# Two transformer blocks on one core: the seams between stages taken by halves of the tokens, and the last norm's row factor applied on the way out of PSUM

### What is the reference?

```python
# first block: layer 0 short convolution, layer 1 dilated attention
h = rms_norm(x, norm_g[i]) * (1 + scale) + shift        # scale, shift, gate = silu(c) @ w_mod + b_mod
y = short_conv_mixer(h, ...) if i == 0 else dilated_mixer(h, ..., cos, sin)
x = x + gate * y
...
x = rms_norm(x, final_g)                                 # the first block's own last norm
# second block
h = rmsnorm(x, g_mix) * (1 + sc_m) + sh_m
x = x + gt_m * dsa_mixer(h, ...)                         # latent attention over the top 256 keys
h = rmsnorm(x, g_ffn) * (1 + sc_f) + sh_f
x = x + gt_f * conv_ffn(h, ...)
return rmsnorm(x, g_final)
```

### Which lines change?

- The last two output blocks of a stage (`last_pair`) go by halves: both blocks for the first half of the tokens, then both for the second, in between whose matmuls the first half's sums, root and spread are put.
- The first two products of the next stage (`first_pair`) go by halves too, interleaved with the norm of the first half and then of the second; their evictions come afterwards (`evict_pair`).
- The third rope weight stands ahead of the first two modulation blocks in the list of items; the rope tables are loaded right after the last output product of the convolution, ahead of the parking of `x`.
- The norm of `x` that closes the first block (`first_norm`) follows the first two products of the latent stage instead of preceding them.
- At the end, `x` times the gain is written by ScalarE (`x_g`) as each output block is done; it is turned, and the rows are multiplied by the row factor as they leave PSUM (VectorE and ScalarE, half a row each).

```diff
@@ weight_items
         if hd == 0:
-            items += ropes[:2] + mods[:2]
-        for n in range(2 if hd == 0 else 0, 2 * G_RATES):
-            items += [ropes[n], mods[n]]
+            items += ropes[:3] + mods[:2] + [ropes[3]] + mods[2:4] + [ropes[4], mods[4], ropes[5], mods[5]]
+        else:
+            for n in range(2 * G_RATES):
+                items += [ropes[n], mods[n]]
@@ Plan
+    def norm_sums(self, tag, h):
+        self.token_sums(tag, 0, h)
+        if tag == "dil":
+            self.token_sums(tag, 1, h, "second_sum")
+        self.add("root", tag, 0, h, D)
+        if tag == "dil":
+            self.add("second_root", tag, h)
+
+    def norm_spread(self, tag, h):
+        return self.spread(tag, 2 if tag == "dil" else 0, h, ("xn", tag, h, KD - 1))
+
+    def last_pair(self, ring, source, tag):
+        blocks = [self.take_block() for _ in range(2)]
+        self.load_all()
+        kt, rooms = self.items[blocks[0]].kt, {}
+        for j, n in enumerate(blocks):
+            rooms[j] = self.take(ring, *self.read_by("out", (tag, KD - 2 + j), 0))
+            self.add("mul", n, 0, 0, kt, rooms[j], source)
+        for j, n in enumerate(blocks):
+            self.add("out", tag, KD - 2 + j, n, 0, rooms[j])
+            self.after_product("out", (tag, KD - 2 + j), 0)
+        room = None
+        for at in range(2 * kt + 1):
+            j, k = divmod(at, kt)
+            if at == 4:
+                self.norm_sums(tag, 0)
+            if tag != "ffn3" and at == min(2 * kt, 12 if tag == "dil" else 10):
+                room = self.norm_spread(tag, 0)
+            if at == 2 * kt:
+                break
+            if k == 0:
+                rooms[j] = self.take(ring, *self.read_by("out", (tag, KD - 2 + j), 1))
+            self.add("mul", blocks[j], 1, k, k + 1, rooms[j], source)
+            if at == kt - 1:
+                self.slot_free[self.slot[blocks[0]]] = ("product", blocks[0], 1)
+                if tag != "ffn3":
+                    self.hand_on()
+                    self.load_all()
+                self.add("out", tag, KD - 2, blocks[0], 1, rooms[0])
+                self.after_product("out", (tag, KD - 2), 1)
+        self.slot_free[self.slot[blocks[1]]] = ("product", blocks[1], 1)
+        return blocks[1], rooms[1], room
+
+    def first_pair(self, ring, tag, left, gain_col, shift_col):
+        src, which, (n_out, room_out, room) = ("h", tag), 2 if tag == "dil" else 0, left
+        steps = self.norm_steps(tag, 0, gain_col, shift_col, which, room)
+        for k in range(3):
+            steps[k]()
+        self.add("out", tag, KD - 1, n_out, 1, room_out)
+        steps[3]()
+        self.after_product("out", (tag, KD - 1), 1)
+        self.hand_on()
+        self.load_all()
+        blocks = [self.take_block() for _ in range(2)]
...
+        steps[4]()
+        mul(blocks[0], 0, 0, 4)
+        self.norm_sums(tag, 1)
+        steps[5]()
+        steps[6]()
+        mul(blocks[1], 0, 0, 4)
+        room = self.norm_spread(tag, 1)
+        steps[7]()
+        steps[8]()
+        for n in blocks:
+            mul(n, 0, 4, KD)
+        for step in self.norm_steps(tag, 1, gain_col, shift_col, which, room):
+            step()
+        for k in (0, 4):
+            for n in blocks:
+                mul(n, 1, k, k + 4)
+        return blocks, rooms
@@ end
+        self.add("out", "ffn3", KD - 1, n, 1, room)
+        self.after_product("out", ("ffn3", KD - 1), 1)
+        for i in range(3):
+            for u in range(2):
+                turn(i, u)
+            self.add("store", i)
+        self.norm_sums("ffn3", 1)
+        for i in range(3, NT):
...
@@ vector
-                elif kind == "last_norm":
...
                 elif kind == "turn_out":
                     i, u, room = a
                     if u == 0:
+                        q.wait_ge(*at("inverse_root", "ffn3", 0, i // 4))
                         q.wait_ge(*at("out_turned", i, u))
-                        e.tensor_copy(o_rows[:, i, 0:HALF], bank_of(room)).then_inc(*up("o_rows_v", i))
+                        e.tensor_scalar(o_rows[:, i, 0:HALF], bank_of(room), factor[:, 0, i:i + 1], None, ALU.mult).then_inc(*up("o_rows_v", i))
@@ scalar, norm_high
+                    if tag in ("dil", "lat"):
+                        q.wait_ge(*at("product", out_items[tag], h))
@@ scalar
+                elif kind == "x_g":
+                    d, h = a
+                    q.wait_ge(*at("x_out", "ffn3", d, h))
+                    e.activation(x_g[:, d, half_of(h)], x[:, d, half_of(h)], ACT.Copy, scale=par("g_final_2", d)).then_inc(*up("x_g", d, h))
@@ sync
-                elif kind == "enter_dilated":
+                elif kind == "load_rope":
                     q.wait_ge(*at("product", out_items["conv1"], 1))
-                    q.wait_ge(*at("h_lo_v", "conv1", 1, KD - 2))
-                    q.wait_ge(*at("h_lo_g", "conv1", 1, KD - 1))
-                    e.dma_start(x_park, x[:, :, :]).then_inc(*landed("park", "dil"))
                     e.dma_start(cos[:, :], ins["rope_cos"]).then_inc(*landed("in_tables", 0))
...
+                elif kind == "enter_dilated":
+                    q.wait_ge(*at("x_out", "conv1", KD - 1, 1))
+                    e.dma_start(x_park, x[:, :, :]).then_inc(*landed("park", "dil"))
```

More of the change, by code:

```diff
@@ L472, in product_pair, with evict_pair @@
                 self.add("mul", n, h, kt - 1 if late else 0, kt, rooms[h, n], source)
+        self.evict_pair(blocks, roles, rooms)
+    def evict_pair(self, blocks, roles, rooms):
         for n in blocks:
@@ L485, in product_pair, with load_all @@
             self.look_ahead()
+    def load_all(self):
+        while self.load_next():
+            pass
+    def norm_sums(self, tag, h):
[38 more added lines that the diff above has]
+        return blocks[1], rooms[1], room
@@ new lines, in first_pair, with mul @@
+    def first_pair(self, ring, tag, left, gain_col, shift_col):
[9 more added lines that the diff above has]
+        blocks = [self.take_block() for _ in range(2)]
+        rooms = {}
+        def mul(n, h, k0, k1):
+            if k0 == 0:
+                rooms[h, n] = self.take(ring, *self.first_read_by(tag, blocks.index(n), h))
+            self.add("mul", n, h, k0, k1, rooms[h, n], src)
+        steps[4]()
[15 more added lines that the diff above has]
+        return blocks, rooms
@@ L487, in read_by, with first_read_by @@
+    def first_read_by(self, tag, j, h):
+        role, key = {"conv1": ("rope", (0, j)), "dil": ("lat_c", (j,)), "lat": (("ffn_u", "ffn_v")[j], (0,))}[tag]
+        return self.read_by(role, key, h)
     def read_by(self, role, key, h):
@@ L497, in after_product @@
                 self.square(tag, which, h, d, scaled)
+            if tag == "ffn3":
+                self.add("x_g", d, h)
         if role == "lat_c":
@@ L528, in spread, with norm_steps, step @@
         return room
[L530 to L547, removed]
+    def norm_steps(self, tag, h, gain_col, shift_col, which, room):
+        tiles = {}
+        def step(k):
+            if k < KD:
+                tiles[k], after = self.wide("h_lo_g" if k % 2 else "h_lo_v", tag, h, k)
+                self.add("norm_high", tag, h, k, gain_col, shift_col, which, room, tiles[k], after)
+            if k:
+                self.add("norm_low", tag, h, k - 1, shift_col, tiles[k - 1])
+        return [lambda k=k: step(k) for k in range(KD + 1)]
     def finish_sum(self):
@@ L604, in conv @@
         for h in range(NH):
-            self.norm_half("x", h, 0, 0, 0, self.x_rooms[h])
+            for step in self.norm_steps("x", h, 0, 0, 0, self.x_rooms[h]):
+                step()
         self.add("conv_edges")
@@ L628, in conv @@
             self.finish_sum()
-            for d in range(KD):
+            for d in range(KD if g == 0 else KD - 2):
                 self.product(ring, ("y", g), "out", f"conv{g}", d)
         self.add("gain", KD, 4 * KD, "norm_g", KD)
+        self.add("leave_conv")
+        self.left = self.last_pair(ring, ("y", 1), "conv1")
     def dilated(self):
@@ L635, in dilated @@
         o_banks = self.ring([(6, 7)])
[L636 to L641, removed]
+        self.add("load_rope")
+        opened = self.first_pair(self.all_rooms, "conv1", self.left, KD, 3 * KD)
         self.add("enter_dilated")
@@ L708, in dilated @@
                 if gi == 0:
-                    self.product_pair(wide_banks, src, [("rope", (0, n)) for n in range(2)], False)
+                    self.evict_pair(opened[0], [("rope", (0, n)) for n in range(2)], opened[1])
                     enter(0)
                     self.turn = 8
-                    modulation(6 * KD)
-                    modulation(6 * KD + 1)
                     continue
@@ L718, in dilated @@
                     self.product(banks, src, "rope", gi, n)
-                    modulation(6 * KD + 6 * hd + 2 * g + n)
+                    for c in (2 * g + n,) if hd else ((), (), (0, 1), (2, 3), (4,), (5,))[2 * g + n]:
```

(55 more changed lines are left out.)

### What does the profiler show before the change?

The page is one execution under the profiler, slowest core; times in us unless marked ns, Lnnn a source line. Parts: engine busy times, 40 slices in busy tenths (PEclk is TensorE's granted clock), DMA queues, the critical chain, the costliest instruction groups (busy, mean ns, idle before and its releaser), DMA issues.

```text
span 3078.5 us, 33756 instructions
## 1 busy us (share of the span) xinstructions
PE 2826.4 (92%) x13053; PEld 2274.7 (74%) x13053; DVE 1421.9 (46%) x2742; ACT 1107.7 (36%) x2075; POOL 991.5 (32%) x669
## 2 busy tenths in 40 slices
PE   5999999599999999999979998678898999999998
PEld 4777877488787887888867755446686888888886
DVE  5444444446454464453544467979524211212224
ACT  5111112344344433443443557854524212122122
POOL 2222232354434344343422444231223323233231
PEclk7999999899999999999989998899999999999998
DMA  5332332322222222222221220000111111111111
GB/s 201 89 82 69 83 96 62 106 70 69 57 65 61 57 69 57 57 69 57 62 77 41 73 60 14 8 1 1 62 48 35 42 55 52 45 55 37 55 40 68
DMA packets 302777, 185.22 MB, mean 60 GB/s; under 512 B 11742, under 2 KB 296986, under 8 KB 301338
## 3 DMA queue, kind: packets, MB, share of 16 engines
q1 hardware_dynamic: 301466, 178.88, 19.9%
q10 hardware_dynamic: 1152, 4.19, 0.4%
HBM read 169.77 MB, written 13.28 MB: 59 GB/s over the span
## 4 chain that ended last, share of the span: by engine, by line
PE 76%; DVE 11%; issue 3%; POOL 3%; ACT 3%; DMA 2%; SPq 1%; DVEq 0%; POOLq 0%; ACTq 0%
PE psum L1289 64%; PE psum L1405 3%; PE psum L1354 2%; DVE top_t L1872 2%; DVE work_t L1874 2%; DMA w_raw_t<-in_conv_w_in 1%; POOL w_lo_t L2356 1%; PE psum L1383 1%; PE psum L1527 1%; DVE w_raw_t L1589 1%; PE psum L1422 1%; PE psum L1497 1%; PE psum L1344 1%; DVE w_raw_t L1586 1%; SPq L2455 1%
## 5 line engine op out<-in xcount | busy, mean ns | idle before, releaser
L1289 PE MATMUL psum<-h_hi_t,w_hi_t 128*128 128x512 f32 x2576 | 1048.6, 407 | 75.2 <-POOL w_lo_t L2356 47.9
L1289 PE MATMUL psum<-h_hi_t,w_lo_t 128*128 128x512 f32 x2576 | 1018.5, 395 | 0.0
L1289 PE MATMUL psum<-h_lo_t,w_hi_t 128*128 128x512 f32 x2576 | 1017.4, 395 | 0.0
L2356 POOL TENSOR_TENSOR w_lo_t<-w_raw_t,w_hi_t 128x1024 fp32r<-128x1024 f32 (+4 forms) x223 | 484.0, 2170 | 1639.2 <-ACT w_hi_t L2031 1639.2
L1289 PEld LDWEIGHTS psum<-h_hi_t,w_hi_t 128*128 128x128 f32 x2576 | 492.8, 191 | 189.0 <-issue 55.8
L1289 PEld LDWEIGHTS psum<-h_hi_t,w_lo_t 128*128 128x128 f32 x2576 | 491.7, 191 | 107.4
L1289 PEld LDWEIGHTS psum<-h_lo_t,w_hi_t 128*128 128x128 f32 x2576 | 492.8, 191 | 98.1 <-issue 0.5
L2031 ACT ACTIVATE w_hi_t<-w_raw_t 128x1024 fp32r<-128x1024 f32 (+4 forms) x223 | 211.5, 949 | 525.0 <-DMA w_raw_t<-in_conv_w_in 245.2
L1671 DVE SCALAR_TENSOR_TENSOR x_t<-psum,mod_t,x_t 128x512 f32<-128x512 f32 x128 | 95.9, 750 | 304.9 <-PE psum L1289 304.8
L2147 ACT ACTIVATE prob_t<-prob_t,stat_t 128x256 f32<-128x256 f32 (+2 forms) x192 | 88.2, 460 | 241.3 <-DVE stat_t L1753 241.3
L1718 DVE TENSOR_TENSOR rot_t<-psum,cos_t 128x512 f32<-128x512 f32 x96 | 66.1, 689 | 209.8 <-PE psum L1289 191.8
(11 more groups left out here) (260 smaller groups left out, 3904.3 us busy)
## 6 DMA issues: line engine op xcount, KB each, us to landing
w_raw_t<-in_dil_w_in SPq DMA_DIRECT2D x64, 512.0 KB, 4.3
w_raw_t<-in_ada_w SPq DMA_DIRECT2D x48, 512.0 KB, 5.6
w_raw_t<-in_f_w_in SPq DMA_DIRECT2D x44, 512.0 KB, 3.8
w_raw_t<-in_conv_w_in SPq DMA_DIRECT2D x32, 512.0 KB, 4.5
w_raw_t<-in_w_mod SPq DMA_DIRECT2D x32, 512.0 KB, 5.6
w_first_t<-in_w_mod SPq DMA_DIRECT2D x8, 1024.0 KB, 14.0
x_park<-x_t SPq DMA_DIRECT2D x2, 4096.0 KB, 12.0
x_t<-x_park SPq DMA_DIRECT2D x16, 512.0 KB, 6.1
```

The source lines that it names most:

```text
L1289: done = e.matmul(bank_of(room), wp[:, s, k, :], ap[:, k, half_of(h)], start=(k == 0 and i == 0), stop=(k == kt - 1 and i == 2))
L2356: e.tensor_tensor(w_lo[:, s, 0:kt, :], w_raw[:, n % RAW, 0:kt, :], w_hi[:, s, 0:kt, :].bitcast(F32), ALU.subtract).then_inc(*up("w_lo", n))
```

### How long did it take before?

| | before |
|---|---|
| time, median of 3 (lowest, highest) | 3074.36 us (3073.88, 3078.52) |
| time of the profiled execution | 3080.3 us |
| its span | 3078.5 us |
| PE busy | 2826.4 us, 92% |
| PE weight load busy | 2274.7 us, 74% |
| DVE (VectorE), ACT (ScalarE), POOL (GpSimd) busy | 46%, 36%, 32% |
| mean granted TensorE clock | 0.956 of full |
| share of the chain that ended last: PE, DVE, issue, POOL, ACT | 76%, 11%, 3%, 3%, 3% |

### What happened to the run time?

New time over old: 1.0019, so close to no change.

The changed kernel takes 3083.08 us (median of 11, 3078.95 to 3089.02) against 3077.02 us before (median of 11): a ratio of 1.0019, 95% interval 1.0011 to 1.0027. It is slower by 0.2%, where 2% faster was forecast. The profiled execution spans 3082.4 us against 3078.5.

The account below looks back on a forecast made before the run. TensorE was taken to bound the kernel (92% busy). Gains of 30, 8 and 6 us after the three mixers and 16 at the end sum to 60, less 2 for two weights, giving 3016 us, range 2998 to 3038.

Parts of the forecast that it names:

- gains of 30, 8 and 6 us at the three seams: Time won where the next stage opens after the first, second and third mixers: 30, 8 and 6 us.
- The end: Kernel end: each half's norm and one root chain leave the path; 34.0 us shrink to about 18, 16 gained.
- The 2 us taken off for the two weights: Deduction of 2 us from the 60 us sum, because the last pair needs two weights at once.
- After the first mixer: Earlier weight split and table loads end a 23.53 us wait; 37.7 us lost before, 30 gained.
- The 8 us left for the opening pair: After the first mixer: 8 us left, as the norm has 5.4 us of matmuls to hide under and VectorE feeds the pair.
- After the second and third mixers: 10.9 and 8.8 us lost before; 10.9 us of matmuls about match sum, root and spread; 8 and 6 gained.
- The second weight of the opening pair, priced at 2.5 us: After the second and third mixers: still split only after the last product, which keeps about 2.5 us each.
- 10.9 and 8.8 us: Losses read after the second and third mixers, from product end to pair end, beyond 21.8 us of matmuls.
- The way to a slower kernel that the forecast named: Rope banks and parking x hold TensorE after the first mixer; moved norm delays top-k: about 3085 us; slower 0.03.

### Why was the prediction wrong?

The prediction said 3016 us, 2% faster; measured were 3083.08 against 3077.02, 0.2% slower. **The main cause of the slower time: at the seams between stages the new order put steps that the next matmul needed behind steps that it did not need, on engines that take their steps in order, and TensorE waited there; this used up the 16.7 us won at the end and more.** At the seams TensorE's lead over the kernel before changed by 0.0, -15.2 and -8.3 us. Four moves in the order alone, with no work taken away, brought the same change to 3052.85 us against 3076.83, a ratio of 0.993 where it had been 1.0019: the spread of the first half ahead of the second half's eviction, the low part of h ahead of the second opening weight's split, the factors of the first block's last norm ahead of the latent evictions, and a look ahead of four weight blocks instead of three in the dilated stage.

That explains the sign and about half of the miss. The forecast had gains of 30, 8 and 6 us at the three seams; measured were 0.0, -15.2 and -8.3, and with the four moves 10.2, 1.0 and -2.3, all by the starts of the same matmuls. The other half, some 35 us, no run recovered.

That VectorE, ScalarE and GpSimd serve their queues strictly first in, first out, and that matmuls start in program order, is what the Trainium skill says ("PSUM — Partial Sum Buffer", section "Engine vs sequencer instructions"). By that rule a ready factor waits for whatever stands ahead of it, and the traces agree: the factor at the third seam was ready at 2312.64 us, and its diagonal started at 2319.01.

**The end: right.** Forecast were 34.0 us from the last product to the end of the span shrinking to 18, a gain of 16. It shrank to 15.0, a gain of 19.0; 16.7 us of it are net, since the first half's sums now stand among the last products and lengthen them. The 2 us taken off for the two weights that the last pair of a stage needs at once were right too: TensorE waited 0.8, 0.2, 0 and 1.1 us for the second one at the four ends.

**After the first mixer: the mechanism was right, and the step that failed is that 30 of 37.7 us would be gained and last.** The wait of 23.53 us for the third product's weight fell to 1.06, and this product started 20.6 us earlier, 17.1 of them won at this seam. The 8 us left for the opening pair were too few: from the last output product's end to the third product it takes 40.5 us, 18.7 more than the 21.8 of the bare matmuls, with slow matmuls and waits for the spread (1.5 us), for h (2.5 and 4.1) and for the weight. And what was won did not last. By putting three rope weights ahead of the first two modulation blocks, the change left two modulation blocks in a row ahead of the fourth and of the fifth rope weight. The look ahead spans three blocks, so these two were split late, and TensorE waited 6.00 us for each. At the seventh product nothing was left of the gain. With a look ahead of four blocks 7.6 us were kept beyond the stage; so for this part the stage was not paced by something else, as could have been thought. I had read the list's new order for the one weight that was late before, and not for the ones behind it.

**After the second and third mixers: the step that failed is that the second half's matmuls (10.9 us) cover the first half's sum, root and spread, so that nothing is lost ahead of the last product's end.** The 48 matmuls ahead of that end took 19.6 and 18.1 us where they had taken 11.0: 8.6 and 7.1 us lost in a stretch for which the forecast had no term. They are long enough, but the diagonal on VectorE stood behind the second half's eviction, square and sum. I had compared durations and not the order. Moved ahead, it took 5.7 and 5.6 us off these two seams, TensorE waited for it no more, and the kernel fell to 3071.07 against 3074.63. The square it waited for stood in turn behind a weight's split on ScalarE, and the sum ran beside GpSimd's half of the split in 2.41 us instead of 0.69 (third seam).

The reading of these two seams was also off. The forecast took 1712.08 and 2337.82 us for the end of the opening pair, but there the chain of waits leaves TensorE; the pair's last matmul ended at 1718.42 and 2343.25. So not 10.9 and 8.8 us but 17.8 and 14.2 beyond the bare matmuls stood between the last product's end and the pair's end. The change took 4.3 and 2.1 us off that stretch, not 8 and 6.

**The second weight of the opening pair, priced at 2.5 us: undersized.** Its split also held up the low part of h (waits of 4.1, 5.5 and 4.9 us at the three seams). With the low part first, 3.7 us of the 4.9 came back as a wait for the weight itself, and only 2.3 to 2.6 us were saved at each of the last two seams. With all four moves TensorE still waits 2.8 to 3.7 us there at each seam, and the last two seams stand at -1.0 and +2.3 where -8 and -6 were forecast. As the plan stands, two split rooms leave no other moment for it; a third room was not tried.

**Not seen at all:** the spreads for the first block's last norm. They moved behind the opening pair together with that norm, and their diagonals stood behind the latents' squares and sums, so that TensorE stood still for 6.0 us ahead of the third product. The prediction named that norm only as a load on VectorE's choice of keys. With these spreads ahead of the evictions the seam gained 6 to 8 us, and the norm's 16 operations later in the stage cost nothing that shows.

**The way to a slower kernel that the forecast named** gave about 3085 us, and 3083.08 were measured; that is luck. It wanted TensorE held after the first mixer as long as before by the rope banks and the parking of x, and VectorE's choice of keys delayed by the moved norm. But the third product started 20.6 us earlier, and through the latent stage the offset went from +13.1 to +12.3 us.

**The clock made the waits dearer.** In the changed kernel's trace TensorE was granted 0.77 of full speed from 1680 to 1690 us and 0.57 from 1690 to 1700, where the kernel before had 0.69 and then 0.97: after a gap, matmuls ran 0.43 to 0.44 us apart instead of 0.23, the pace of the lower of its two levels (1.2 and 2.4 GHz). Some 20 of them did so round the second seam and none before the change, which is an estimated 4 of the 15.2 us. The old order had one long gap at a seam, the new one several, and slow matmuls behind them.

What stays open is most of the other half of the miss. With the four moves it still takes 38.0, 35.6 and 39.2 us from the last output product's end to the third product, where the bare matmuls need 21.8, and some 10 us are lost further on in the first attention head. The first half of the opening pair takes 6.6 and 6.9 us longer than before the change at the last two seams. That the norm can't hand over the tiles of h faster, whatever the order, is the rival for this; no run tested it. Ending VectorE's wait for the second half's root in its middle did not help (3063.33 against 3076.83, 10 us more than with the four moves alone). The wait for the third product's weight in the feed-forward stage, which grew from 3.33 to 6.05 us, was left as it was (6.1 us with the four moves).

### What carries over to other kernels?

A row of a chain that ends on an engine tells when the chain leaves the engine, not when the work there is done; the end of a group of matmuls is read from TensorE's own timeline. When work of two halves is interleaved to hide a chain, write down, for each engine, what stands directly ahead of every step of the chain; a chain that is short enough by its durations is hidden only if no step of it stands behind work of the other half that is not yet ready. Splitting a seam multiplies the places where an engine can be held, and each short gap can bring slow matmuls after it. When an order is changed to bring one late item forward, check the same rule, here a look ahead of three, for the items that have moved behind it.

### What did the runs show of the hardware?

An addition of two fp32 tiles of 128x512 in SBUF on VectorE takes 0.69 us, and took 2.41 us when it started 0.47 us after a GpSimd subtraction of 2.34 us (2316.67 and 2316.20 us): it ended 0.54 us after GpSimd's operation did. In the changed kernel's trace six of the 74 rows of this addition start inside a GpSimd operation, and they took 1.70 to 2.47 us; no other took over 0.70. The Trainium skill ("SBUF — State Buffer", section "SBUF: two separate sides") calls the port pair that the two engines share an exclusive lock, held for the whole instruction; the trace agrees. The eviction from PSUM with one SBUF operand took 0.74 to 0.75 us in all 128 cases of the changed kernel's trace, 14 of which started inside a GpSimd operation.

Executions of one kernel differ by some microseconds ahead of any changed work: the offset at 529.9 us lay between -4.8 and +0.9 us over the seven changed kernels' traces. Balances taken between two places of one execution were steadier, within about 2 us for the same code at the second seam and 0.3 us at the third.
